# A two-layer attention and RG-LRU encoder on one core: the last input group of the second half in seven products, and five batches of weight sums moved to the last layer

## The chip, the cores and the metric

The kernel runs on one core of a Trainium2 chip. The metric is the device time of one execution in microseconds. Before the change it is 2293.84 us, the median of three runs (2290.21 to 2299.67). All matrix products are in float32, made from rounded parts (float32r).

## The reference

Two layers over a sequence of 1024 tokens with 2048 features, then a last RMSNorm. Each layer is

```
h = rmsnorm(x, norm_gain[l])
proj = einsum('bsd,de->bse', h, w_in[l])          # 2048 -> 4352
q, k, v, g_attn, x_rnn, g_rnn = split(proj)
attn = swa_sink_attention(q, k, v, sinks[l])      # chunks of 64, window 128, rotary positions
xc = causal_conv(x_rnn, conv_w[l], conv_b[l])     # width 4
rnn = rg_lru(xc, ...)                             # gates by 64 x 64 blocks, scan over time
mixed = concat([attn * silu(g_attn), rnn * silu(g_rnn)])
x = x + einsum('bse,ed->bsd', mixed, w_out[l])    # 2048 -> 2048
```

The two large projections are the work that matters here: 2048 x 4352 and 2048 x 2048 weights for each layer and all tokens.

## The kernel before

**Tiling.** The sequence is cut into two halves of 512 tokens (`h` = 0, 1), and each half goes through both layers (`l` = 0, 1), so there are four passes: (0,0), (0,1), (1,0), (1,1). A pass has 25 groups of 256 output columns: 17 for the input projection (zone "in": group 0 keys and values, 1 to 4 queries, the others gates and recurrent inputs; group 16 is the last gate group) and 8 for the output projection (zone "out", groups 17 to 24). The 16 feature tiles of the contraction are taken two at a time, so a plain group is 8 units, and a unit is 2 feature tiles x 2 output tiles x 3 partial products = 12 matmuls of 128x512. The three partial products are those of the rounded part and the rest: ScalarE writes the rounded part of a 256 KB weight tile (L942, `weight_hi`), VectorE the rest (L1344, `weight_lo`), and TensorE multiplies high with high, high with low and low with high.

**Seven products.** For the groups listed in `SEVEN` a part of the contraction (4 of the 8 pairs of feature tiles) is seen as a 2 x 2 matrix of weight blocks times a 2 x 2 matrix of operands, whose token halves have 256 columns, and it is done with seven products in the manner of Strassen and Winograd in place of eight: four "lead" units, which run inside the group before, and three "late" units, each of 12 matmuls of 128x256 (L740). The other 4 pairs stay plain units of 12 matmuls of 128x512 (L719). The products read three whole blocks of weights (A11, A12, A22), four sums of blocks (S1 to S4) and, in four of the products, sums of operands (`xsum_in`, `xsum_out`). Between the lead and the late units ScalarE and VectorE combine the banks (`lead_copy_out`, `lead_half_sum`, `lead_sums`, `lead_copy_back`: two ScalarE copies and four VectorE operations of 128x256).

**Weight sums.** GpSimd builds S1 to S4 in HBM by DMAs alone: copies (L631) and adding DMAs (L637), one batch of one or two groups after another. A batch has four copies and four adds of 512 KB each when it holds two groups, 256 KB each when it holds one. `BATCH` puts the output zone first (batches 0 to 5), then the input zone of layer 0 (6 to 10) and of layer 1 (11 to 15). `OPENS` makes GpSimd wait for TensorE's progress (`unit_done`) before two of them: batch 5 waits for pass (0,1), slot 1, and batch 11 for pass (1,0), slot 4. A slot is an eighth of a group.

**Ready parts.** In the first half no input group is done in seven products, but the groups in `BUILT` are computed block by block ("block" units, 12 matmuls of 128x512 as well), and seven of their eight weight tiles are stored to HBM after the split, rounded part and rest side by side, 512 KB each (L543, `weight_cuts`). In the second half these come back as ready parts (L512), with no work for ScalarE and VectorE. Only the four sums are still split.

**Order.** Every engine runs one program written out by slots. SyncE loads unit u + 6 into a ring of six when TensorE has done unit u (L515, L512), and the split is made three units ahead. Also on SyncE's queue: the input x, the stores of the first half's output, the spill of x in pass (1,1) and its return (`RELOAD`, eight transfers two slots apart), which may start only when the operand sums of the input zone, which lie over x, have been read.

```
IN_LAST = 15
IN_SEVEN = {(0, 0): (), (0, 1): (), (1, 0): range(7, IN_LAST + 1), (1, 1): range(7, IN_LAST + 1)}
RELOAD = UPG * IN_LAST + 7
...
    if mine and ahead:
        return [t[:2], p[:1], p[1:2], p[2:3], a[:2], a[2:], t[2:], p[3:]]
    if mine:
        return [t[:1], t[1:2], p[:1], t[2:], p[1:2], [], p[2:3], p[3:]]
...
                if n in OPENS:
                    pool.wait_ge(built[S4], 32 * n - 16)
                    add(S4, n - 1, A12)
                    pool.wait_ge(unit_done, at_unit(*OPENS[n]))
```

Of the kernel before, what the change touches and what calls it, by code (L numbers as in the profile page):

```python
# [62 lines left out]
STREAM += [(g, j) for g in range(2, PG + OG) for j in range(UPG)]  # L63
X_EARLY = 8
WARM = 9
IN_LAST = 15
IN_SEVEN = {(0, 0): (), (0, 1): (), (1, 0): range(7, IN_LAST + 1), (1, 1): range(7, IN_LAST + 1)}
SEVEN = {(h, l): (*IN_SEVEN[h, l], *range(PG + 2, PG + (7 if (h, l) == (LAST, DEPTH - 1) else 8)))
         for h in range(HALVES) for l in range(DEPTH)}
# [155 lines left out]
SPILL_AT = 1  # L225
RELOAD = UPG * IN_LAST + 7
START_SUMS = 8
OPENS = {5: (0, 1, 1), 11: (1, 0, 4)}
XQ = 166
LATE = 5  # L230
XS = O0 + (OG - 1) * UPG + 1
# [13 lines left out]
def build(nc, xt, w, blocks, gates, par, fgain, cossin, ident, out):  # L245
    with ExitStack() as ctx:
# [179 lines left out]
        def at_unit(h, l, s):  # L426

            return CUM[h, l, s]
# [190 lines left out]
        def _(pool):  # L619
# [7 lines left out]
            def copy(to, batch, what):  # L627

                l, g, size = BATCH[batch]
                src = (blocks[WHOLE[what], l, g:g + size] if what in WHOLE else sums[SUMS[what], l, g:g + size])  # L630
                pool.dma_start(sums[SUMS[to], l, g:g + size].rearrange("g r e -> (g r) e"),  # L631
                               src.rearrange("g r e -> (g r) e")).then_inc(built[to], 16)

            def add(to, batch, what):

                l, g, size = BATCH[batch]
                pool.dma_start(sums[SUMS[to], l, g:g + size].rearrange("g r e -> (g r) e"),  # L637
                               blocks[WHOLE[what], l, g:g + size].rearrange("g r e -> (g r) e"),
                               accum_op=ALU.add, max_dma_last_dim=4 * 4 * TOK).then_inc(built[to], 16)

            pool.wait_ge(unit_done, START_SUMS)
            for n in range(len(BATCH) + 1):
                now, before = n < len(BATCH), n > 0
                if before:
                    copy(S4, n - 1, S2)
# [4 lines that stand above are left out]
                if now:  # L650
# [5 lines left out]
                    add(S3, n, A21)  # L656
                if before and n not in OPENS:
                    pool.wait_ge(built[S4], 32 * n - 16)
# [1266 lines left out]
```

## Time and profile before

| | |
|---|---|
| median of three runs | 2293.84 us (2290.21 to 2299.67) |
| profiled execution, its own time | 2285.01 us |
| span of the profile | 2283.2 us |
| TensorE matmul busy | 2275.7 us (100%) |
| VectorE, ScalarE busy | 1568.7 us (69%), 1315.0 us (58%) |
| DMA traffic | 447.01 MB, mean 196 GB/s |
| granted TensorE clock | 1.00 of full |

The profile is one execution, with the time of every instruction and DMA. Its own time, 2285.01 us, is 1.8 us longer than the span from the first to the last instruction, and all three timed runs are longer than it. The busy share of TensorE counts time in which a matmul is under way; the other engines only cost time where TensorE comes to wait for them, so the views to read are TensorE's waits and how early each unit's weights are there.

### The profile page before, as it was taken

The page shows a single profiled execution, that of the slowest core. Times are in us where ns is not written, and L with a number is a line of the kernel's source. Part 1 is how long each engine was busy: PE and PEld are TensorE (multiplying, and loading weights), DVE is VectorE, ACT ScalarE, POOL GpSimd, SP SyncE. Part 2 cuts the span into 40 slices and gives each one's busy share as a digit, 9 for nine tenths or more (in the row PEclk, how much of TensorE's full clock was granted, in tenths as well). Part 3 has the DMA queues.
Part 4 walks back from the last instruction along what each step waited for, and adds up shares of the span by engine and source line. Part 5 has one row for each costly group of instructions (what it writes and reads, how often), then busy time and mean ns, then how long its engine had stood idle before and what let it go on. Part 6 is the DMA issues. An engine that isn't in the chain of part 4 may idle for free.

```text
span 2283.2 us, 38210 instructions
## 1 busy us (share of the span) xinstructions
PE 2275.7 (100%) x14446; PEld 1939.6 (85%) x14446; DVE 1568.7 (69%) x2594; ACT 1315.0 (58%) x2536; POOL 84.9 (4%) x138
## 2 busy tenths in 40 slices
PE   9999999999999999999999999999999999999998
PEld 7888888899888888889988888888988888888898
DVE  7658778656546876856677777785568468778555
ACT  7558666444455867645565575663446557566444
POOL 1110000000111000000011100000000000000000
PEclk9999999999999999999999999999999999999999
DMA  8987777544788777644479866654545346666444
GB/s 255 258 234 259 238 241 239 156 135 142 212 245 233 252 235 240 214 142 138 139 233 267 263 206 203 214 190 146 141 130 170 99 134 196 208 202 196 140 134 153
DMA packets 173271, 447.01 MB, mean 196 GB/s; under 512 B 20768, under 2 KB 25120, under 8 KB 167200
## 3 DMA queue, kind: packets, MB, share of 16 engines
q1 hardware_dynamic: 165744, 381.56, 52.4%
q0 software_dynamic: 6912, 62.92, 11.4%
q8 instruction: 114, 1.87, 0.3%
q14 instruction: 69, 0.57, 0.1%
q10 hardware_dynamic: 432, 0.10, 0.0%
HBM read 365.85 MB, written 141.56 MB: 222 GB/s over the span
## 4 chain that ended last, share of the span: by engine, by line
PE 98%; DMA 1%; DVE 0%; ACT 0%; issue 0%; POOL 0%; ACTq 0%; DVEq 0%; POOLq 0%
PE proj L719 74%; PE proj L740 18%; PE ps_at L848 2%; PE ps_at L823 1%; PE ps_at L867 1%; PE proj L759 1%; DMA wall<-in_w 1%; PE proj L786 0%; ACT wcut L942 0%; PE ps_at L674 0%; DVE acc L1439 0%; ACT operand L979 0%; PE ps_at L801 0%; ACT sqr L1005 0%; DVE operand L1416 0%
## 5 line engine op out<-in xcount | busy, mean ns | idle before, releaser
L719 PE MATMUL proj<-operand,wcut 128*128 128x512 f32 x7512 | 1745.2, 391 | 0.3 <-DVE operand L1416 0.3
L719 PEld LDWEIGHTS proj<-operand,wcut 128*128 128x128 f32 x7512 | 1400.0, 188 | 297.4 <-issue 9.6
L1344 DVE TENSOR_TENSOR wcut<-wall,wcut 128x512 fp32r<-128x512 f32 x799 | 550.1, 688 | 537.1 <-ACT wcut L942 530.5
L942 ACT ACTIVATE wcut<-wall 128x512 fp32r<-128x512 f32 x798 | 501.9, 629 | 596.9 <-DMA wall<-in_w 322.8
L740 PEld LDWEIGHTS proj<-operand,wcut 128*128 128x128 f32 x1476 | 187.8, 191 | 6.5
L740 PE MATMUL proj<-operand,wcut 128*128 128x256 f32 x1476 | 189.8, 283 | 0.0
L740 PE MATMUL proj<-xsum_out,wcut 128*128 128x256 f32 x1104 | 136.8, 283 | 0.0
L740 PEld LDWEIGHTS proj<-xsum_out,wcut 128*128 128x128 f32 x1104 | 134.9, 192 | 0.6
L740 PE MATMUL proj<-xsum_in,wcut 128*128 128x256 f32 x864 | 111.8, 284 | 0.0
L740 PEld LDWEIGHTS proj<-xsum_in,wcut 128*128 128x128 f32 x864 | 107.9, 191 | 3.5 <-issue 1.7
L1048 ACT ACTIVATE gy<-proj 32x512 f32<-32x512 f32 x144 | 85.0, 590 | 14.9 <-PE proj L719 9.5
L1100 ACT ACTIVATE prob<-ps_at,stat 128x128 f32<-128x128 f32 x256 | 90.2, 367 | 0.7
L1139 ACT ACTIVATE sqr<-ps_at,pars 64x512 f32<-64x512 f32 x64 | 43.8, 684 | 63.0 <-PE ps_at L867 62.5
L1113 ACT ACTIVATE mixed<-ps_at 64x256 f32<-64x256 f32 x128 | 48.6, 380 | 43.0 <-PE ps_at L848 40.5
L1005 ACT ACTIVATE sqr<-x 128x512 f32<-128x512 f32 x62 | 37.0, 635 | 55.6 <-DVE x L1654 55.6
L1654 DVE TENSOR_TENSOR x<-proj,x 128x512 f32<-128x512 f32 x62 | 39.9, 686 | 39.7 <-PE proj L719 39.6
L1439 DVE TENSOR_TENSOR acc<-acc,sqr 128x512 f32<-128x512 f32 x80 | 55.2, 690 | 4.9 <-ACT sqr L1005 0.2
L637 POOL DMA_DIRECT2D weight_sums<-in_blocks x64 | 51.5, 876 | 180.4 <-DMA weight_sums<-weight_sums 92.4
L1100 ACT ACTIVATION_READ_ACCUMULATOR prob<-ps_at,stat 128x1 f32 x256 | 52.7, 206 | 0.0
L1539 DVE TENSOR_TENSOR gy<-proj,rstd 128x512 f32<-128x512 f32 x56 | 38.5, 687 | 19.6 <-PE proj L719 19.0
L1607 DVE SCALAR_TENSOR_TENSOR xc<-xr,pars,xc 128x512 f32<-128x512 f32 x64 | 47.9, 749 | 1.4
L631 POOL DMA_DIRECT2D weight_sums<-in_blocks x32 | 16.1, 510 | 852.2 <-PE proj L719 851.9
(186 smaller groups left out, 1733.6 us busy)
## 6 DMA issues: line engine op xcount, KB each, us to landing
wall<-in_w SPq DMA_DIRECT2D x494, 256.0 KB, 2.8
weight_cuts<-wcut SPq DMA_DIRECT2D x126, 512.0 KB, 3.9
wcut<-weight_cuts SPq DMA_DIRECT2D x126, 512.0 KB, 4.2
weight_sums<-in_blocks POOLq DMA_DIRECT2D x84, 512.0 KB, 6.6
wall<-weight_sums SPq DMA_DIRECT2D x164, 256.0 KB, 2.7
wall<-in_blocks SPq DMA_DIRECT2D x141, 256.0 KB, 2.8
weight_sums<-weight_sums POOLq DMA_DIRECT2D x28, 512.0 KB, 5.0
x<-in_xt SPq DMA_DIRECT2D x16, 512.0 KB, 3.7
```

The source lines that it names most:

```text
L637: pool.dma_start(sums[SUMS[to], l, g:g + size].rearrange("g r e -> (g r) e"), blocks[WHOLE[what], l, g:g + size].rearrange("g r e -> (g r) ...
L719: last = pe.matmul(bank_of(l, 2 * g + m)[:, :], wcut[:, n % RING, a, c:c + P], operand[:, k, b, :], start=(i == 0 and k == 0), stop=(k == ...
L740: last = pe.matmul(bank_of(l, 2 * g + m)[:, HT * half:HT * half + HT], wcut[:, n % RING, a, P * i:P * i + P], src, start=(kind == "lead" a ...
L848: last = pe.matmul(ps_v[HD * i:HD * i + HD, t, :, :], vkey[kv][rows, 2 * c + b, :], probT[rows, :, i, :, SB * b:SB * b + SB], start=b == 0 ...
L942: act.activation(wcut[:, u % RING, 0, :], wall[:, u % RING, 1, :], ACT.Copy).then_inc(w_hi, 1)
L1048: act.activation(gy[dst:dst + 32, 1, :], bank_of(l, tile)[src:src + 32, :], ACT.Copy).then_inc(shift_done, 1)
L1100: act.activation(prob[:, odd, i, pair, :], ps_s[:, odd, i, pair, :], ACT.Exp, scale=HD ** -0.5, bias=stat[:, 1, odd, i, pair:pair + 1], ac ...
L1113: act.activation(mixed[HD * odd:HD * odd + HD, TPK * kv:TPK * kv + TPK, t0:t0 + CH], ps_v[HD * i:HD * i + HD, :, odd, :], ACT.Copy).then_i ...
L1139: act.activation(r_in[a:a + HD, :], ps_at[a:a + HD, 3, :], ACT.Tanh, scale=0.5, bias=pars[a:a + HD, l, C_BR + j:C_BR + j + 1]).then_inc(r_ ...
L1344: dve.tensor_tensor(wcut[:, u % RING, 1, :], wall[:, u % RING, 1, :], wcut[:, u % RING, 0, :].bitcast(F32), ALU.subtract).then_inc(w_lo, 1)
L1439: ins = dve.tensor_tensor(acc[:, :], acc[:, :], sqr[:, k % 2, :], ALU.add)
L1607: mark(dve.scalar_tensor_tensor(xc[:, :], src, wc, xc[:, :], ALU.mult, ALU.add))
```

## The change

Two constants. `IN_LAST` goes from 15 to 16, so in both passes of the second half group 16 is done in seven products too. What follows from it: group 16 is in `BUILT` of both layers, so the first half computes it block by block and stores seven ready parts of 512 KB in each pass; the last batch of weight sums of each layer's input zone (batches 10 and 15) holds two groups and not one; group 15 has the four lead units of group 16 in it; and `RELOAD` is 8 slots later in every pass that reloads x. `OPENS` lets batch 11, and with it the last five batches, start at pass (1,1), slot 12, and not at pass (1,0), slot 4.

```
-IN_LAST = 15
+IN_LAST = 16
...
-OPENS = {5: (0, 1, 1), 11: (1, 0, 4)}
+OPENS = {5: (0, 1, 1), 11: (1, 1, 12)}
```

On TensorE (PE), groups 15 and 16 of pass (1,0). The names `xsum_in_54` to `57` are the operand sums of the input zone. Before:

```order
L740 MATMUL proj<-operand,wcut 128x256 x24
L719 MATMUL proj<-operand,wcut 128x512 x12
L740 MATMUL proj<-xsum_in_54,wcut 128x256 x3
L740 MATMUL proj<-xsum_in_55,wcut 128x256 x3
L740 MATMUL proj<-xsum_in_56,wcut 128x256 x3
L740 MATMUL proj<-xsum_in_57,wcut 128x256 x3
L719 MATMUL proj<-operand,wcut 128x512 x288
```

With the change, the end of group 15 and all of group 16:

```order
L719 MATMUL proj<-operand,wcut 128x512 x12
L740 MATMUL proj<-operand,wcut 128x256 x24
L719 MATMUL proj<-operand,wcut 128x512 x12
L740 MATMUL proj<-xsum_in_54,wcut 128x256 x3
L740 MATMUL proj<-xsum_in_55,wcut 128x256 x3
L740 MATMUL proj<-xsum_in_56,wcut 128x256 x3
L740 MATMUL proj<-xsum_in_57,wcut 128x256 x3
L719 MATMUL proj<-operand,wcut 128x512 x192
```

The plain stretch of 288 matmuls behind group 15's last late unit is 192 now; of the 96 that went, 48 are group 16's plain units, spread between its late units and group 15's end, and 48 became seven units of 12 matmuls of 128x256.

On SyncE's queue (SP), the loads and stores of group 16 in the first half:

```order
-L515 DMA wall<-in_w 128x512
-L543 DMA weight_cuts<-wcut 128x1024
-L515 DMA wall<-in_w 128x512 x2
-L565 DMA x<-in_xt 128x1024
...
+L515 DMA wall<-in_blocks 128x512
+L543 DMA weight_cuts<-wcut 128x1024
+L515 DMA wall<-in_blocks 128x512
+L543 DMA weight_cuts<-wcut 128x1024
```

Where there were loads alone a load and a store alternate, as in the groups before it, and the reload of x comes behind them.

On GpSimd's queue (POOL), the last batch of layer 0's input zone and the opening of batch 11:

```order
+L631 DMA weight_sums<-weight_sums 16x8192 [waits built5,built3,built1]
+L637 DMA weight_sums<-in_blocks 64x2048 [waits built5]
 L631 DMA weight_sums<-in_blocks 16x8192 [waits unit_done]
 L631 DMA weight_sums<-in_blocks 16x8192
```

The batch's transfers are twice as large as before (16x8192 for 16x4096), and the wait on `unit_done` stands at the same place in the queue, for a value that TensorE reaches 583 us later.

## Rows read from the trace of the kernel before

**Rows 1.** The page's head and its busy times.
```profile
span 2283.2 us, 38210 instructions
...
PE 2275.7 (100%) x14446; PEld 1939.6 (85%) x14446; DVE 1568.7 (69%) x2594; ACT 1315.0 (58%) x2536; POOL 84.9 (4%) x138
```

**Rows 2.** Waits of PE: who for whom, us in total, times, longest.
```profile
PE ps_at L674 <- POOL ones L620: 1.0, 1, 1.0
...
PE proj L719 <- DVE operand L1416: 0.3, 1, 0.3
```

**Rows 3.** The chain in order of time, pass (1,1): start us, us, what.
```profile
1717.10 92.52 PE proj L719 x408
```

**Rows 4.** Timeline of PE, one whole group in seven products (start us, us).
```profile
1609.07 3.04 PE L740 MATMUL proj<-operand,wcut 128*128 128x256 f32 x24
1611.94 8.35 PE L719 MATMUL proj<-operand,wcut 128*128 128x512 f32 x36
1620.13 1.59 PE L740 MATMUL proj<-operand,wcut 128*128 128x256 f32 x12
1621.56 5.92 PE L740 MATMUL proj<-xsum_out,wcut 128*128 128x256 f32 x48
1627.32 2.91 PE L719 MATMUL proj<-operand,wcut 128*128 128x512 f32 x12
1630.07 1.11 PE L740 MATMUL proj<-operand,wcut 128*128 128x256 f32 x8
```

**Rows 5.** Windows of five stretches: busy times, then PEclk, DMA share, GB/s.
```profile
933.00:955.00 22.00, 22.00 (x98) 18.18 (x98) 16.84 (x27) 12.35 (x18) 0.00 (x0) 1.00 0.77 252
955.00:977.00 22.00, 22.00 (x99) 18.22 (x98) 19.94 (x32) 15.74 (x26) 0.00 (x0) 1.00 0.32 96
1217.00:1250.00 33.00, 33.00 (x173) 27.07 (x172) 23.22 (x38) 16.36 (x27) 4.78 (x8) 1.00 0.93 272
1771.00:1798.00 27.00, 27.00 (x121) 22.37 (x120) 12.14 (x19) 12.36 (x22) 0.00 (x0) 1.00 0.33 97
1853.00:1892.00 39.00, 39.00 (x340) 34.16 (x339) 24.57 (x41) 21.68 (x51) 0.00 (x0) 1.00 0.53 166
```

**Rows 6.** Timeline of POOL: a last batch of two groups, and batches 11 and 15.
```profile
136.72 0.99 POOL L631 DMA_DIRECT2D weight_sums<-in_blocks  x2
...
168.50 0.77 POOL L637 DMA_DIRECT2D weight_sums<-in_blocks  x1 [4.54 <-DMA weight_sums<-weight_sums]
...
1160.98 1.02 POOL L631 DMA_DIRECT2D weight_sums<-in_blocks  x2 [411.15 <-PE proj L719]
...
1280.39 0.99 POOL L631 DMA_DIRECT2D weight_sums<-in_blocks  x2
```

**Rows 7.** Loads of 256 KB (tile in_w) from 1161 to 1316 us.
```profile
DMA to landing us min/median/max: 2.5/5.4/10.9
```

**Rows 8.** The same loads from 1771 to 1852 us.
```profile
DMA to landing us min/median/max: 2.5/2.6/2.8
```

**Rows 9.** Loads of ready parts, 512 KB (tile weight_cuts), from 1301 to 1316 us.
```profile
DMA to landing us min/median/max: 4.3/5.0/6.2
```

**Rows 10.** The same from 1862 to 1892 us.
```profile
DMA to landing us min/median/max: 3.2/3.5/4.4
```

**Rows 11.** Timeline of SP and of DVE in pass (1,1), groups 1 and 2.
```profile
1744.37 13.93 SPq L515 DMA_DIRECT2D wall<-in_w  x6
...
1755.88 0.69 DVE L1344 TENSOR_TENSOR wcut<-wall,wcut 128x512 fp32r<-128x512 f32 x1
```

**Rows 12.** Timeline of SP and of PE in pass (1,1), group 7.
```profile
1881.57 5.83 SPq L512 DMA_DIRECT2D wcut<-weight_cuts  x3
...
1885.45 1.59 PE L740 MATMUL proj<-operand,wcut 128*128 128x256 f32 x12
...
1894.31 2.92 PE L719 MATMUL proj<-operand,wcut 128*128 128x512 f32 x12
```

**Rows 13.** Tile weight_sums on SP, 1800 to 1880 us: first and last load of layer 1's sums.
```profile
L515 SPq DMA_DIRECT2D wall<-weight_sums x7: 319/319/327, 1847.6 to 1878.8; - x7
```

## The prediction

> **What bounds the kernel now.** I read the page's busy times first. TensorE's matmuls are under way for 2275.7 of 2283.2 us and VectorE, the next, for 69% [rows 1]. A busy share alone does not say that TensorE never waits for data, so its waits come second: the longest is 1.0 us, at the start, and the matmuls of the projections wait once, for 0.3 us [rows 2]. The trace has no wait for weights after the start. So time can be won only by taking matmul time away, and lost by making TensorE wait where it does not now. Everything that the change does to ScalarE, VectorE, GpSimd and the DMA queues costs nothing as long as each unit's weights are there in time; what it costs if they are not is the second half of the sum. Third, then, come the views of how early the weights are: the times of loads from issue to landing, and the DMA's share by stretch.
>
> **Term 1: the matmuls.** A matmul of 128x512 in an undisturbed stretch takes 92.52 / 408 = 0.2268 us from one to the next [rows 3], so a plain group of 96 takes 21.77 us. A whole group in seven products, 48 matmuls of 128x512 and 84 of 128x256 (24 + 12 + 48), runs from 1609.07 to 1630.07, which is 21.00 us [rows 4]. It contains no other work, as group 16 contains none on TensorE in these slots. The saving is 0.77 us for each group and **1.54 us** for the two passes. Put as prices: 84 matmuls of 256 columns have 21.00 - 48 x 0.2268 = 10.11 us, 0.1204 us each, which is 0.0070 us over half of a 512-column one; 84 such surcharges, 0.59 us, eat much of the 1.36 us that an eighth of half a group's work is worth. The bounds are 0, if a bank or a ready part is waited for in just the new units, and 1.36 us per group, 2.7 us in all, if the surcharge vanished; I take 1.54, since rows 4 are the same code on the same engine. The granted clock is 1.00 in every stretch of rows 5, so both prices are at the same level.
> The Trainium skill (TensorE: Matmul & The Clock Gate, "Back-to-back issue gap") gives N / 2.4 GHz plus 2.5 ns for one matmul after another. By it a matmul of 512 columns takes 215.8 ns and one of 256 takes 109.2 ns, both shorter than in rows 3 and 4, and the two groups would save 2 x (48 x 215.8 - 84 x 109.2) ns = 2.4 us. That is an estimate from the page; the rows decide, and it changes no case below.
>
> **Term 2: the split and the small operations, second half: nothing.** Each of the two groups loses 4 of its 8 splits, 0.69 us of VectorE apiece [rows 11], and gains four VectorE operations and two ScalarE copies of half as many columns as a split. Even at a full split's time each, VectorE comes out no heavier. The four operations stand between the last lead unit and the first late one, where a late and a plain unit of group 15, 1.45 + 2.73 us, cover them; all eight input groups before have the same order and no wait is recorded there. The reload of x is 8 slots later but its first pair is read 9 slots after its new place, so it is hidden; if it were not, the residual additions and then the banks would be late.
>
> **Term 3: stores and block loads in the first half: nothing.** Group 16 of (0,0) and (0,1) gets seven stores of 512 KB. Group 15 does this now: 252 GB/s at a DMA share of 0.77, against 96 GB/s and 0.32 in group 16 [rows 5], and TensorE does not wait in either. The stores are queued ahead of loads on SyncE, as in group 15. The larger batch 10 adds 2.1 MB of traffic behind everything else in its pass, and is read hundreds of us later.
>
> **Term 4: the five batches, moved.** They run from 1160.98; batch 15 begins at 1280.39, so four take 119.4 us [rows 6]. They leave that stretch, where loads of 256 KB took 5.4 us in the median and up to 10.9 [rows 7], and where the DMA was at 0.93 and 272 GB/s [rows 5]. Since nothing waited there in the profile, this gives 0 back. They now begin when slot 12 of (1,1) is done; the load that this frees is issued at 1744.37 [rows 11]. At the same pace batch 15 begins at 1863.8 and, holding two groups now, takes as long as such a last batch did, 136.72 to 168.50 and some 5 us to land: it ends near **1901**. At the shorter pace that 27 us a batch would make it is 1890.
> Is that in time? The first sum of layer 1 is loaded at 1847.6 [rows 13], and batch 11's S1 to S3 are done within 30 us of 1744, so there are some 70 us to spare; the last groups have more. GpSimd's waiting holds up nothing else, as its queue has nothing else.
> Does the traffic make TensorE wait? Two places. (a) From 1744 to 1852 the DMA moves 97 GB/s now, and loads take 2.6 us [rows 5, 8]. With the batches I expect what rows 7 show. The thinnest point is slot 18: its split starts on VectorE at 1755.88 and ends at 1756.57, and TensorE begins with it at 1717.10 + 180 x 0.2268 = 1757.9 [rows 3, 11]. What makes it late is VectorE, with the keys; its load has 11.5 us from 1744.37 to 1755.88, of which ScalarE needs 0.63. With 10.9 us the load would cost just about nothing. (b) From 1853 on, the ready parts of 512 KB come in: 166 GB/s now, loads 3.5 us, up to 4.4 [rows 5, 10]. A batch of 4.2 MB in 30 us is 140 GB/s, and 166 + 140 = 306 is more than the 272 that rows 5 show as the most moved. The batches will slow, and the loads too. The shortest time from issue to use is that of the plain unit used at 1894.31, the second of three loads issued from 1881.57, when the lead unit that begins at 1885.45 shows the slot before it free: 8.8 us [rows 12]. In the only stretch where ready parts met a batch they took 5.0, up to 6.2 us [rows 9]; that batch was of one group, and the overlap short. From below, nothing waits and the cost is 0. From above, each of the two groups under the overlap has one load at 10.9 us, 2.1 us late, and its neighbours as late again: some 6 us. I take **0**, as 6.2 is the nearest row, and keep 6 for the range.
>
> **The sum.** 2 x 0.77 = 1.54 us less: 2285.01 becomes 2283.5 for the profiled execution. The profiled execution is 8.83 us under the median of the runs; taken off that median the forecast is **2292.3 us**. A measurement of this kernel can tell about 0.5%, 11.5 us, from no change, so this is no change.
>
> **The rivals.**
> *A short wait (chance 0.20).* Loads of ready parts over 8.8 us in groups 7 and 8 of (1,1), or a split after slot 18 that is late by a load: 1 to 8 us of waiting, net 2292 to 2300. For it: 306 against 272 GB/s. Against it: 6.2 us in rows 9.
> *Slower, by a queue that is crowded out (0.06).* From 1853 on GpSimd's transfers win the DMA engines and ready loads hardly move. The rest of the sums is a batch of 4.2 MB and a quarter of one, 5.2 MB; at 272 GB/s that is 19 us in which TensorE gets nothing, less 5 us of slack (8.8 less 3.5): +14, net +12.5, 2306 us. It decides once ready loads take over 8.8 us for unit after unit. Against it: in (1,0) loads beside the batches landed in 10.9 us at worst, and nothing waited [rows 2, 7].
 Whether the packets matter here the loads of rows 9 and their successors show; this is the mechanism under which the rival above would come true.
> *Faster (0.04).* The timed runs are 5 to 15 us over the profiled one. If they lose that by late weights in the crowded stretch of (1,0), which the profile was spared, moving the batches gives it back: 1.5 + 8.8 = 10.3 us off the median, 2283.5; somewhat more is needed to pass 11.5. Against it: nothing in the trace shows such a wait.
> *Seven products save nothing (0.05).* If the new lead units wait for the bank of group 14, or the late ones for VectorE, the 1.54 us go: 2293.8. The earlier groups speak against it.
> The forecast itself, under 1 us from the sum, has 0.65.
>
> **The numbers.** 2292.3 is the likeliest case. The range takes in the runs' own spread (2290.2 to 2299.7, and 2285.0 in the profile), the short wait above and the gain of the fourth case below: 2285 to 2300. Same has 0.65 + 0.20 + 0.05 and part of nothing else: 0.90; slower 0.06, faster 0.04.
>
> **What the profile after would show.** TensorE 1.5 us less busy, its waits still under 2 us in all, and groups 15 and 16 of both passes together 0.77 us shorter. No POOL DMA between 1161 and 1744, five batches from about 1743, the last issue near 1895. DMA at 0.85 to 0.93 there, loads at 5 us. The loads of ready parts in group 7 of (1,1) at 5 to 8 us. The prediction is wrong if TensorE waits for ready parts or ACT and DVE after 1744, or if the first half's group 16 shows a wait.

## The result and the profile after

The changed kernel takes 2300.52 us (median of 13 runs, 2292.93 to 2305.06) beside 2290.13 us for the kernel before (13 runs, 2287.57 to 2299.67): a ratio of 1.0040, 95% interval 1.0029 to 1.0050. It is **slower by about 9 us, 0.4%**, where a gain of 1.5 us was forecast; the time lies just outside the range of 2285 to 2300. Before's median over these 13 runs is 3.7 us under that of the three runs shown ahead.

The profiled execution of the changed kernel has its own time of 2293.89 us. The page's head and busy times:

```profile
span 2292.1 us, 38402 instructions
...
PE 2276.8 (99%) x14518; PEld 1941.3 (85%) x14518; DVE 1565.6 (68%) x2594; ACT 1310.2 (57%) x2532; POOL 84.2 (4%) x138
```

Against [rows 1] the span grew by 8.9 us, while VectorE and ScalarE have a little less to do. TensorE's busy time shows 1.1 us more and not 1.5 less. The ends of matmuls are modelled and can cover part of a wait, so it is not the place to read the 1.5 us while there are waits; in spread_last below, which has the same matmuls and few waits, it is 2274.3 us, 1.4 under before. The longest waits are:

```profile
PE ps_at L848 <- issue: 3.6, 2, 2.4
PE proj L719 <- DVE wcut L1344: 1.6, 3, 0.5
PE ps_at L867 <- DVE xcut L1621: 1.1, 2, 0.8
PE ps_at L674 <- POOL ones L620: 1.0, 1, 1.0
PE proj L719 <- DVE mixed L1539: 0.8, 1, 0.8
PE proj L719 <- DVE xr L1595: 0.6, 1, 0.6
```

Of these only the fourth was there before [rows 2]. They name small operations, or none ("issue"), and the other five do not add up to 8.9 us, as a modelled end can cover part of a wait. Better is the length of each group, from its first matmul to the next group's first in the timeline of TensorE. The groups on which the argument rests, for all kernels of this study (one profile each, us; "6+7" is groups 6 and 7 together; the kernels below the second row are explained with the experiments):

| kernel | (0,0) 6+7 | (0,0) 16 | (0,1) 7+8 | (0,1) 16 | (1,0) 5 | (1,0) 15+16 | (1,0) 17 | (1,1) 7+8 | (1,1) 17 |
|---|---|---|---|---|---|---|---|---|---|
| before | 51.1 | 21.8 | 50.9 | 21.8 | 23.1 | 36.99 | 21.8 | 49.0 | 21.8 |
| changed | 51.9 | 22.6 | 56.1 | 22.6 | 23.1 | 36.23 | 22.2 | 51.1 | 22.6 |
| seven_alone | 52.8 | 22.6 | 59.7 | 22.6 | 23.4 | 36.23 | 22.2 | 49.0 | 22.1 |
| moved_alone | 52.2 | 21.8 | 50.9 | 21.8 | 23.1 | 36.99 | 21.8 | 50.5 | 21.8 |
| mixed_later | 50.8 | 21.8 | 57.4 | 21.8 | 23.1 | 36.23 | 21.8 | 54.7 | 21.8 |
| batch10_later | 52.1 | 22.6 | 50.9 | 22.6 | 23.1 | 36.23 | 22.0 | 52.7 | 22.1 |
| spread_mixed | 50.8 | 21.8 | 50.9 | 21.8 | 24.9 | 36.23 | 21.8 | 49.0 | 21.8 |
| before_spread | 50.8 | 21.8 | 50.9 | 21.8 | 23.5 | 37.00 | 21.8 | 49.0 | 21.8 |
| spread_alone | 50.8 | 22.6 | 50.9 | 22.6 | 23.5 | 36.24 | 22.1 | 49.0 | 22.2 |
| before_shifted | 51.5 | 21.8 | 55.7 | 21.8 | 23.1 | 36.99 | 21.8 | 49.0 | 21.8 |
| spread_more | 50.8 | 21.8 | 50.9 | 21.8 | 23.1 | 36.23 | 21.8 | 49.0 | 21.8 |
| spread_last | 50.8 | 21.8 | 50.9 | 21.8 | 23.1 | 36.24 | 21.8 | 49.0 | 21.8 |

Groups that are not in the table differ by at most 1.6 us between kernels, but for group 18 of (0,1) in spread_more (3.2 us). The second row minus the first reads: 0.76 us won twice in groups 15 and 16, as forecast; 5.2 us lost in groups 7 and 8 of pass (0,1); 2.1 us in groups 7 and 8 of (1,1); 0.8 + 0.9 + 0.4 + 0.8 = 2.9 us in and behind group 16 of all four passes; and 0.8 us in groups 6 and 7 of (0,0), where both programs are the same. That is 9.5 us net, and 0.6 us came back at the start and elsewhere: 8.9.

**Group 16.** ScalarE in pass (0,0), from the start of group 16 at 385.8 (start us, us, what, and the idle time before it with what ended it):

```profile
391.54 0.63 ACT L987 ACTIVATE operand<-mixed 128x512 fp32r<-128x512 f32 x1 [1.47 <-PE proj L719]
396.98 0.63 ACT L987 ACTIVATE operand<-mixed 128x512 fp32r<-128x512 f32 x1 [4.81 <-PE proj L719]
397.51 0.62 ACT L942 ACTIVATE wcut<-wall 128x512 fp32r<-128x512 f32 x1
398.16 1.15 ACT L987 ACTIVATE operand<-mixed 128x512 fp32r<-128x512 f32 x2
```

and what this does to TensorE in the chain in order of time:

```profile
396.98 0.64 ACT operand L987
397.64 0.56 DVE operand L1421
398.25 0.70 DVE wcut L1344
...
402.10 0.69 DVE wcut L1344
402.80 0.04 issue
402.84 7.32 PE proj L719 x31
```

L987 is `mixed_hi`: it writes `mixed` over the operand tiles of the input projection, for the output projection. Tile k may go once the last unit that reads it is done (`READ`). A plain group 16 reads the tiles in order, two each unit, and the table `MS + k // 2` with MS = 129 follows it. Blocks read every second tile of four pairs at once: of the four block units those of slots 128 and 129 read tiles 0, 2, 8 and 10, those of 130 and 131 tiles 1, 3, 9 and 11. So the copy of tile 1, still in its place at slot 129, stands on ScalarE's queue until slot 131 is done; that is the idle time of 4.81 us above. Behind it stand the weight splits, behind ScalarE's half of a split VectorE's, and TensorE catches up with both.

**Groups 7 and 8 of pass (0,1).** GpSimd's last DMAs of batch 10 in the changed kernel:

```profile
722.75 0.99 POOL L631 DMA_DIRECT2D weight_sums<-in_blocks  x2
...
754.43 0.52 POOL L631 DMA_DIRECT2D weight_sums<-weight_sums  x1 [8.78 <-DMA weight_sums<-in_blocks]
759.19 0.77 POOL L637 DMA_DIRECT2D weight_sums<-in_blocks  x1 [4.25 <-DMA weight_sums<-weight_sums]
```

In the kernel before the same batch, half as large, issues its last DMA 10 us earlier:

```profile
749.07 0.77 POOL L637 DMA_DIRECT2D weight_sums<-in_blocks  x1 [4.22 <-DMA weight_sums<-weight_sums]
```

Group 7, the first whose weights are stored, begins at 737.0, so the sums and the stores meet for some 10 us longer. The windows of PE busy, DMA share and GB/s show it; first the changed kernel, with (1,1) and (0,0) behind:

```profile
737.00:765.00 28.00, 25.35 (x196) 20.02 (x195) 20.08 (x32) 20.80 (x46) 2.58 (x4) 1.00 0.92 272
765.00:793.00 28.00, 26.17 (x199) 20.59 (x198) 22.48 (x42) 20.52 (x45) 0.00 (x0) 1.00 0.84 273
1880.00:1906.00 26.00, 24.88 (x232) 21.23 (x231) 20.26 (x34) 19.18 (x44) 2.06 (x3) 1.00 0.90 288
386.00:408.00 22.00, 21.48 (x95) 17.44 (x95) 13.94 (x22) 14.57 (x24) 0.00 (x0) 1.00 0.80 251
```

then the kernel before, in the same two groups:

```profile
735.90:761.30 25.40, 25.40 (x197) 20.43 (x196) 21.45 (x36) 21.48 (x47) 2.07 (x3) 1.00 0.87 274
761.30:786.80 25.50, 25.50 (x198) 20.48 (x197) 21.77 (x39) 19.90 (x44) 0.00 (x0) 1.00 0.69 236
```

Before, the first of the two moved as many bytes as it does now, 274 GB/s at a share of 0.87, and nothing waited. That the slack was just enough there is tested below by before_shifted. The chain of the changed kernel tells how the delay reaches TensorE:

```profile
755.49 0.66 DVE wcut L1344
756.15 5.09 DMA weight_cuts<-wcut
761.31 6.49 DMA wall<-in_blocks
767.82 0.64 ACT wcut L942
```

A ring slot is free for the next load only when its store has landed, so two transfers stand one behind the other, 5.09 and 6.49 us for medians of 4.0 and 2.9. Then ScalarE, which idled 2.93 us for this load, does the attention and gate work of the slot late, and TensorE comes to wait at L848, where the page names no releaser and the operand is `probT`, and for `xcut` and `xr`, and here not for weights. That is why the waits above name so many lines.

**Pass (1,1).** The batches begin at 1751.37 there. Up to the last of them, TensorE is never idle (first the stretch and its length, then as in the windows above):

```profile
1751.00:1859.00 108.00, 108.00 (x589) 88.62 (x588) 61.40 (x105) 59.60 (x121) 19.52 (x30) 1.00 0.88 245
```

In groups 7 and 8 it waits. Loads of ready parts from 1860 to 1900, against [rows 10]:

```profile
L512 SPq DMA_DIRECT2D wcut<-weight_cuts x9: 319/320/326, 1869.3 to 1899.6; - x9
...
DMA to landing us min/median/max: 4.6/6.2/9.0
```

The chain there runs through the load of a sum, which ScalarE and VectorE have to split:

```profile
1881.39 6.85 DMA wall<-weight_sums
1888.26 0.64 ACT wcut L942
1889.00 0.70 DVE wcut L1344
...
1892.76 0.69 DVE mixed L1539
1893.50 0.50 PE proj L719
```

### The profile page after: what moved, and what is told of

The parts are those of the page before. It is cut to its first block, busy times and chain, and to the rows that moved or that the text cites. A ratio compares the mean times of both kernels' runs of the same rounds, so it can differ in the third digit from the quotient of the medians.

```text
span 2292.1 us, 38402 instructions
## 1 busy us (share of the span) xinstructions
PE 2276.8 (99%) x14518; PEld 1941.3 (85%) x14518; DVE 1565.6 (68%) x2594; ACT 1310.2 (57%) x2532; POOL 84.2 (4%) x138
## 4 chain that ended last, share of the span: by engine, by line
PE 91%; DVE 3%; DMA 3%; ACT 1%; issue 1%; SPq 0%; ACTq 0%; DVEq 0%; POOL 0%; POOLq 0%
PE proj L719 68%; PE proj L740 19%; PE ps_at L848 1%; PE ps_at L823 1%; PE ps_at L867 1%; DMA wall<-in_w 1%; DMA wall<-in_blocks 1%; DVE wcut L1344 1%; PE proj L759 1%; DVE operand L1421 1%; DMA weight_cuts<-wcut 1%; DMA wall<-weight_sums 0%; ACT wcut L942 0%; ACT operand L987 0%; PE proj L786 0%
## 5 line engine op out<-in xcount | busy, mean ns | idle before, releaser
L719 PE MATMUL proj<-operand,wcut 128*128 128x512 f32 x7416 | 1725.9, 391 | 3.1 <-DVE wcut L1344 1.6
L1344 DVE TENSOR_TENSOR wcut<-wall,wcut 128x512 fp32r<-128x512 f32 x791 | 544.6, 688 | 545.6 <-ACT wcut L942 539.9
L942 ACT ACTIVATE wcut<-wall 128x512 fp32r<-128x512 f32 x790 | 496.8, 629 | 597.2 <-DMA wall<-in_w 277.1
L740 PE MATMUL proj<-operand,wcut 128*128 128x256 f32 x1548 | 199.3, 283 | 0.3 <-DVE wcut L1344 0.3
L740 PE MATMUL proj<-xsum_in,wcut 128*128 128x256 f32 x960 | 123.7, 284 | 0.0
L740 PEld LDWEIGHTS proj<-xsum_in,wcut 128*128 128x128 f32 x960 | 119.6, 191 | 3.5 <-issue 1.7
L637 POOL DMA_DIRECT2D weight_sums<-in_blocks x64 | 50.9, 858 | 174.8 <-DMA weight_sums<-weight_sums 92.2
L1421 DVE TENSOR_TENSOR operand<-mixed,operand 128x512 fp32r<-128x512 f32 x64 | 41.5, 687 | 19.4 <-ACT operand L987 19.0
```

Of the source, the lines that this page charges most:

```text
L719: last = pe.matmul(bank_of(l, 2 * g + m)[:, :], wcut[:, n % RING, a, c:c + P], operand[:, k, b, :], start=(i == 0 and k == 0), stop=(k == ...
L740: last = pe.matmul(bank_of(l, 2 * g + m)[:, HT * half:HT * half + HT], wcut[:, n % RING, a, P * i:P * i + P], src, start=(kind == "lead" a ...
L942: act.activation(wcut[:, u % RING, 0, :], wall[:, u % RING, 1, :], ACT.Copy).then_inc(w_hi, 1)
L1344: dve.tensor_tensor(wcut[:, u % RING, 1, :], wall[:, u % RING, 1, :], wcut[:, u % RING, 0, :].bitcast(F32), ALU.subtract).then_inc(w_lo, 1)
L1421: dve.tensor_tensor(operand[:, k, 1, :], mixed[:, k, :], operand[:, k, 0, :].bitcast(F32), ALU.subtract).then_inc(op_lo, 1)
```

## The experiments

Ratios are to the kernel before, run on the same chip in the same job, with 95% intervals; medians in us. A distance between kernels of different jobs is taken from their ratios. The changed kernel's profile is of one of its shortest executions (2293.89 us, median 2300.52), so a wait in it can be smaller than what the usual execution loses.

**The two parts apart.** seven_alone is the changed kernel with the batches where they were:

```
 IN_LAST = 16
-OPENS = {5: (0, 1, 1), 11: (1, 1, 12)}
+OPENS = {5: (0, 1, 1), 11: (1, 0, 4)}
```

> Group 16 in seven products, the batches opened as before the change. Theory A (the loss has two sources, the operand copies that now wait in group 16, some 3 us, and the doubled batch 10 that runs into the stores of group 7 of pass (0,1), some 5 us; the moved batches cost some 2 us): this kernel has the first two and not the third, so 6 to 8 us slower than before, with stretches of 22.6 us in group 16 of the first half. Rival B (the moved batches are the loss): within 2 us of before or faster.

Measured: 2304.99 beside 2290.90, ratio 1.0059 (1.0038 to 1.0080). By the ratio that is 13.5 us slower, the right sign and more than the 6 to 8 expected. The wait in groups 7 and 8 of (0,1) is 8.8 us in its profile (59.7 for 50.9), group 16 of the first half takes 22.6 us as in the change, and its seven executions lie far apart (2295.88 to 2313.5). So the whole loss comes with the seven products, not with the moved batches.

moved_alone is the other part, the changed kernel with group 16 plain:

```
-IN_LAST = 16
+IN_LAST = 15
 OPENS = {5: (0, 1, 1), 11: (1, 1, 12)}
```

> Only the five batches are moved, group 16 stays plain. Theory A: 0 to 2 us slower than before, with at most 2 us of waiting in groups 7 and 8 of pass (1,1) and none in group 16 of any pass. Rival B: 7 us slower or more.

Measured: 2287.13 beside 2290.90, ratio 0.9984 (0.9975 to 0.9992), **faster** by 3.7 us. Both theories expected a loss or nothing. Its profile has 1.5 us of waiting in (1,1) groups 7 and 8, as expected, and is 3.6 us longer than the one profile of before that this study rests on; the many runs say the contrary. Of the 3.6 us, 1.8 lie ahead of group 16 of (0,0), where both programs are the same. What falls away is the crowded stretch of (1,0), which shows 134 GB/s at a DMA share of 0.42 there for 272 and 0.93 [rows 5]:

```profile
1217.00:1250.00 33.00, 33.00 (x147) 27.22 (x145) 24.99 (x40) 17.63 (x28) 0.00 (x0) 1.00 0.42 134
```

That the runs of before wait in this stretch, where its profile did not, is not shown directly. The other profiles speak for it: of the eight kernels that run three batches or more in (1,0), six wait there, 0.3 to 2.0 us in groups 1 to 5 (seven_alone 2.0), and of the four that run one or none there, none does.

**The copies of mixed.** mixed_later is the changed kernel with the copies of all tiles but the last two three slots later, on ScalarE and on VectorE, and the third operand sum of the output zone two slots later:

```
-MS = 129
+MIX_AT = [132 + k // 2 if k < KT - 2 else 139 + 2 * (k % 2) for k in range(KT)]
-T_AT = {(h, l, "out"): (126, 128, 136, 143) for h in range(HALVES) for l in range(DEPTH)}
+T_AT = {(h, l, "out"): (126, 128, 138, 143) for h in range(HALVES) for l in range(DEPTH)}
...
-if s == (MS + k // 2 if k < KT - 2 else MS + 10 + 2 * (k % 2)):
+if s == MIX_AT[k]:
```

> The changed kernel with the copies of mixed into the operands three slots later (and one operand sum of the output zone two slots later), so that ScalarE no longer comes to them before TensorE has read the old ones. Theory A: groups 16 and 17 lose their waits, 2.9 us by the profile of the change, so 2 to 4 us faster than the changed kernel and still 5 to 7 us slower than before. Rival C (group 16 is late because of its stores and block loads on SyncE's queue): the stretches of 22.6 us stay.

Measured: 2298.34, ratio 1.0027 (1.0017 to 1.0037), 0.13% or 3.0 us better than the change's 1.0040, though the two intervals touch and come from different jobs. The profile is plainer: group 16 of the first half and group 17 of the second are at 21.8 us in every pass. The stores and block loads of group 16 are all still there, so rival C is out: the wait was the copies' place. The same profile waits longer than the changed kernel's in groups 7 and 8 of (0,1) and of (1,1), 57.4 and 54.7 us for 56.1 and 51.1, though the edit is not in those groups. So the size of such a wait is not fixed: in groups 6 and 7 of (0,0) kernels with the same program differ by 2 us too.

**Batch 10.** batch10_later opens it a pass later:

```
-OPENS = {5: (0, 1, 1), 11: (1, 1, 12)}
+OPENS = {5: (0, 1, 1), 10: (1, 0, 4), 11: (1, 1, 12)}
```

> The changed kernel with batch 10 opened at pass (1,0), slot 4, and not run straight after batch 9 in pass (0,1). Theory A: groups 7 and 8 of pass (0,1) are back at 25.4 us each, 5 us less than with the change, so 4 to 6 us faster than the changed kernel. Rival D (groups 7 and 8 of pass (0,1) are late for another reason than the sums): they stay at 28.4 and 27.7 us.

Measured: 2293.36, ratio 1.0007 (0.9993 to 1.0021), 0.33% or 7.6 us better than the change, where 4 to 6 were expected, with intervals apart. Groups 7 and 8 of (0,1) are back at 50.9. Rival D is out, and this is the largest part of the loss.

**Size or meeting?** before_shifted is the kernel before, batch 10 with one group, but batches 5 to 10 four slots later:

```
-OPENS = {5: (0, 1, 1), 11: (1, 0, 4)}
+OPENS = {5: (0, 1, 5), 11: (1, 0, 4)}
```

> The kernel before with batches 5 to 10 opened four slots (11 us) later, at slot 5 of pass (0,1), and no other change: batch 10 holds one group, but ends as late as the doubled one does with the change. Theory A (it is the meeting of the sums' end with the stores of groups 7 and 8 that costs, not the size of batch 10): groups 7 and 8 of pass (0,1) take 2 to 6 us more than 50.9 us, and the run is that much slower than before. Rival E (the larger transfers cost by their size): no wait there.

Measured: 2294.59 beside 2290.28, ratio 1.0015 (1.0004 to 1.0026), and groups 7 and 8 of (0,1) at 55.7 for 50.9. Its last DMA is issued later than the changed kernel's, which was at 759.19:

```profile
765.17 0.77 POOL L637 DMA_DIRECT2D weight_sums<-in_blocks  x1 [3.73 <-DMA weight_sums<-weight_sums]
```

Nothing is larger there, so a meeting of the last sums with the stores is enough to cost, and rival E fails as the only cause. That size adds nothing is not shown: this kernel's sums end 6 us later than the changed kernel's, and it loses 3.4 us by its ratio where batch10_later puts the doubled batch at 7.6.

**Spreading the batches.** spread_alone is the changed kernel with

```
-OPENS = {5: (0, 1, 1), 11: (1, 1, 12)}
+OPENS = {4: (0, 1, 1), 9: (1, 0, 4), 13: (1, 1, 12)}
```

so that batches 4 to 8 open in (0,1), 9 to 12 in (1,0) and 13 to 15 in (1,1). spread_mixed has this and the edit of mixed_later; before_spread has this opening and `IN_LAST = 15`.

> Group 16 in seven products, the copies of mixed later as in the run mixed_later, and the batches spread so that none runs beside stores or ready parts: batches 4 to 8 from pass (0,1), slot 1, 9 to 12 from pass (1,0), slot 4, 13 to 15 from pass (1,1), slot 12. Theory A: no waits in groups 6 to 8 and 16, 17 of any pass, so the 1.5 us of the seven products are left and the run is 3 to 7 us faster than before (the median of before lies some 5 us over its profile without waits). Rival: other waits take their place and it stays within 2 us of before.

> The kernel before with the same spread of batches and nothing else. Theory A: no waits in groups 6 to 8 of any pass; 2 to 5 us faster than before, and 1.5 us slower than spread_mixed, which is what two groups in seven products are worth.

> As spread_mixed, without the later copies. Theory A: 2 to 3 us slower than spread_mixed, all of it in groups 16 and 17 (22.6 us for 21.76 in group 16 of the first half). If group 16's wait is hidden by another, there is no difference.

Measured beside 2290.28: spread_mixed 2286.70, 0.9981 (0.9973 to 0.9990); before_spread 2288.06, 0.9989 (0.9980 to 0.9998); spread_alone 2289.31, 0.9997 (0.9989 to 1.0006). The order is the one expected. By the medians of this one job the later copies give 2.6 us, and group 16 in seven products 1.4 us between before_spread and spread_mixed, where 1.5 was worked out, though at this size the two intervals overlap. No kernel waits in groups 6 to 8 of any pass. But group 5 of (1,0) takes 24.9 us in spread_mixed, where the last of four batches and the stores of the first half's output stand together; the next two runs try it.

**Two more spreads.** spread_more and spread_last are spread_mixed with

```
OPENS = {4: (0, 0, 138), 5: (0, 1, 1), 9: (0, 1, 138), 10: (1, 0, 4), 13: (1, 1, 12)}    # spread_more
OPENS = {4: (0, 1, 1), 9: (1, 0, 4), 12: (1, 1, 12)}                                      # spread_last
```

> spread_mixed with two batches more in quiet stretches: batch 4 from pass (0,0), slot 138, 5 to 8 from pass (0,1), slot 1, 9 from pass (0,1), slot 138, 10 to 12 from pass (1,0), slot 4, 13 to 15 from pass (1,1), slot 12. Theory A: in pass (1,0) the sums end before group 5, whose 24.9 us in spread_mixed return to 23.1, so up to 2 us faster than spread_mixed, 5 us faster than before. Rival: the two batches at slot 138 meet the copies and the loads of the first output groups and cost what they save.

> spread_mixed with batch 12 in the last pass too: 9 to 11 from pass (1,0), slot 4, 12 to 15 from pass (1,1), slot 12. Theory A: the sums in (1,0) end before group 5, which takes 23.1 us for 24.9, and those in (1,1) end near 1862, before group 7 needs its ready parts often; 0 to 2 us faster than spread_mixed, 3 to 6 us faster than before. Rival: the fourth batch in (1,1) meets the ready parts and groups 7 and 8 there take more than 49.0 us.

spread_more: 2287.93 beside 2289.53, 0.9990 (0.9981 to 0.9999). Group 5 of (1,0) is back at 23.1, but TensorE waits 3.0 us for VectorE between lead and late units in group 18 of (0,1). The chain there goes back through a load that took 10.64 us; it was issued just behind batch 9's last DMA (1015.60) and five loads of the next input:

```profile
PE proj L740 <- DVE proj L1408: 3.0, 1, 3.0
...
1017.78 10.64 DMA wall<-in_blocks
```

The rival was right for batch 9; batch 4, at the same slot of (0,0), costs nothing in the profile. spread_last: 2285.50 beside 2289.73, 0.9978 (0.9969 to 0.9987), the fastest, **5 us under the kernel before by the ratio and some 14 us under the changed one** (0.9978 against 1.0040). Group 5 of (1,0) is back at 23.1 here too, and groups 7 and 8 of (1,1) stay at 49.0, so its rival fails. Its waits:

```profile
PE ps_at L674 <- POOL ones L620: 1.0, 1, 1.0
PE proj L719 <- DVE gy L1476: 0.9, 1, 0.9
PE ps_at L801 <- DVE xcut L1444: 0.6, 2, 0.4
PE proj L786 <- DVE wcut L1680: 0.2, 1, 0.2
```

Between spread_last and spread_mixed the intervals overlap, and they ran in different jobs, so their order is open.

## Why the prediction was wrong

- **Term 1, the matmuls: right.** 36.99 us became 36.23, 0.76 for 0.77, in both passes. The units are worth what rows 3 and 4 say and no more. The estimate of 2.4 us beside it was too high by 0.9: the Trainium skill (TensorE: Matmul & The Clock Gate, "Back-to-back issue gap") gives that formula for an isolated matmul, and here weight loads and matmuls run in a stream.
- **Term 2, split and small operations at nothing: the step that missed what moved (in the first half the same holds of term 3).** I counted the operations of the lead and late units, and VectorE is indeed no heavier. I did not ask which instructions elsewhere wait for the *order* in which group 16 reads its operand tiles. `mixed_hi` does, its place is a fixed slot, and the order changed in all four passes. It cost 2.9 us in the profile, 1.7 in the first half and 1.2 in the second, and 3.0 us by mixed_later. The order of TensorE's tiles was the row to check, against ScalarE's waits on `unit_done`.
- **Term 3, stores and block loads in the first half at nothing: the step with the largest error.** The new stores in group 16 do cost nothing (mixed_later). What I wrote of batch 10 was that its 2.1 MB come "behind everything else in its pass". They do not: they come at the end of the batch, 759 us into the program, in group 7 of a pass of 25 groups, and that end already touched group 7's stores. In the kernel before, the stretch ran at 274 GB/s without a wait because the sums stopped in time; ended 16 us later, they cost 4.8 us (before_shifted, in the profile). The cost of the doubled batch is 5.2 us in the profile and 7.6 by batch10_later. The stretch to read was where the lengthened thing *ends*; term 3 argues from the windows of groups 15 and 16.
- **Term 4, the moved batches at 0, up to 6: the loss rightly bounded, a gain missed.** The sums came in time, nothing waited in stretch (a), and the ready parts took 6.2 and up to 9.0 us, where 8.8 was named as the point of decision. The last DMA was issued at 1892.95, near the 1895 forecast, but by luck: the batches began 7 us late, as the passes ahead had become longer, and four of them took 108.1 us and not 119.4. The wait was 2.1 us in the profile and up to 5.7 in those of the same batches (mixed_later), inside the bounds, though by way of a sum's load and not only the ready parts. That moving them gives 0 back was wrong: moved_alone is 3.7 us faster as a whole. I had given a gain of this kind 0.04, and only if it were large.
- **The sum and the chances.** No change over 0.5% was forecast with 0.90, and the ratio of 1.0040 is that, if barely. But the sign was wrong and the range too short above: the terms that I set at nothing held 8 to 11 us, and all four rivals looked at pass (1,1) or (1,0), none at the first half. A wait in the first half's group 16 was named as a sign of being wrong, and came, but it had no price. The base was 3.7 us too high, as three runs gave 2293.84 and thirteen 2290.13. That brought the forecast nearer by luck: on the later base the same sum is 2288.6, 11.9 us under the time measured. The rule on queues taking turns, from the Trainium skill (DMA: Bandwidth & Descriptors, "Queues, rings and completion order"), stood beside the rival of a queue crowded out; loads did slow to 9.0 us beside the batches, but none was locked out, and no run here tells the turn by packets from a plain shortage at 272 to 288 GB/s.

## What to carry to other kernels

When a group of work is done in another order, list everything that waits for a count within it, also for buffers that it only frees; a hand-written slot for such an instruction has to move with the order. When a background transfer grows or moves, window the stretch where it will end, not only where it was added, and treat a stretch that is full but without waits as one with no slack. A kernel without a single wait in one profile can still lose some us in its usual runs, so compare many runs before a moved transfer is called worthless.

## What the hardware showed

- Loads of 256 KB land in 2.6 us (the median) without GpSimd's copy and add DMAs and in 5.4, up to 10.9 us, beside them [rows 7, 8]. The fullest windows shown move 272 to 288 GB/s in all, at a busy share of 0.84 to 0.93.
- Matmuls of 256 columns cost 0.1204 us for 0.2268 at 512 [rows 3, 4], so seven products for eight saved 0.76 of the 1.36 us of a plain count.
- The profile of the kernel before was a lucky one: 2285.01 us, where 13 runs have a median of 2290.13. In groups 6 and 7 of (0,0) the seven kernels with the same five batches at the start took 50.8 to 52.8 us, and all five with only four batches there took 50.8, so the fifth batch can be part of what runs lose. The chain in group 6 goes through a load beside that batch (9.43 us before, 10.18 in seven_alone), issued over 15 us ahead of the first store, so loads are slow beside the sums even where no store runs. The rest is open.
